# Three joints of an encoder layer: all-engine meetings taken out, memory dealt out anew, loads moved ahead

### What does this kernel compute?

```python
h = rms_norm(x); q, k, v, cq, ckv, kr = split(h @ w_in)
o_a = dilated_attention(q, k, v, positions)     # 8 heads of 64, three (window, dilation) branches
q_b = [rms_norm(cq) @ w_q_up, roped]; k_b, v_b = rms_norm(ckv) @ w_kv_up, k_pe = rope(kr)
o_b = dense_attention(q_b, k_b, v_b)            # 4 heads of 128 + 64, all 4096 keys
x = x + concat(rms_norm(o_a), rms_norm(o_b)) @ w_out
x = x + cross_attention(rms_norm(x), rms_norm(mem)) @ w_mo        # 256 memory tokens
x = x + (silu(hf @ w_gate) * (hf @ w_up)) @ w_down                # hf = rms_norm(x), width 2816
out = rms_norm(x)
```

### What does the change do?

The three meetings of all engines are removed, and single waits on semaphores stand where a tile's bytes or banks are taken over. The tiles of all stages get new places in on-chip memory, 1 KB more in all. k, q and the first v of pair 0 load during block 7 of the projection, whose tiles now come in the order q, k, cq, v, ckv, kr, pe. The latents and up-projection weights load during the last pair of dilated attention. The normalisation of that pair moves in among the up-projection's evictions, and inside the earlier pairs it comes sooner. The memory's keys move from the first to the second pair of dense attention, the casts of the FFN weights ahead of them, and the first mix, x and gains load at query block 10. The diff, cut to its core:

```diff
--- before.py
+++ after.py
...
-    acc = [view(W1 + i * 32768, [128, 2, S], F32) for i in range(2)]
-    Vt = [view(117504 + i * 8192, [128, 32, 128], BF16) for i in range(3)]
-    qT = [view(142080 + i * 16384, [128, S], BF16) for i in range(2)]
-    kT = [view(150272 + i * 16384, [128, S], BF16) for i in range(2)]
-    kL = {0: view(174848, [128, S], BF16), 1: view(183040, [128, S], BF16)}
-    Pt = [view(191232 + i * 2048, [128, 2, 512], BF16) for i in range(3)]
-    recA = view(197376, [128, 1024], F32)
-    oast = view(201472, [128, S], BF16)
-    OAT = 24576
...
+    acc = [view(51968, [128, 2, S], F32), view(155392, [128, 2, S], F32)]
+    kL = {1: view(84736, [128, S], BF16), 0: view(147200, [128, S], BF16)}
+    qT = [view(98048, [128, S], BF16), view(188160, [128, S], BF16)]
+    kT = [view(106240, [128, S], BF16), view(196352, [128, S], BF16)]
+    Pt = [view(114432 + i * 2048, [128, 2, 512], BF16) for i in range(3)]
+    Vt = {2: view(122624, [128, 32, 128], BF16), 1: view(130816, [128, 32, 128], BF16), 0: view(139008, [128, 32, 128], BF16)}
+    oast = [view(o_, [128, 1024], BF16) for o_ in (92928, 94976, 120576, 204544)]
+    recA = view(206592, [128, 1024], F32)
...
+    cqnT = view(51968, [128, 3, S], BF16)
+    kpeT = view(76544, [128, S], BF16)
+    ckvnT = view(98048, [128, 2, S], BF16)
...
+    mix = view(68352, [128, 8, 512], BF16)
...
+    X = [view(98048, [128, 4, D], F32), view(122624, [128, 4, D], F32)]
...
+    actT = [view(o_ + i * 1024, [128, 512], BF16) for o_, n_ in ((192256, 12), (115456, 3), (204544, 7)) for i in range(n_)]
...
-    TILES = ([("q", i) for i in range(4)] + [("k", i) for i in range(4)] + [("cq", i) for i in range(3)] + [("ckv", i) for i in range(2)]
-             + [("kr", i) for i in range(2)] + [("v", i) for i in range(4)] + [("pe", i) for i in range(4)])
...
+    TILES = ([("q", i) for i in range(4)] + [("k", i) for i in range(4)] + [("cq", i) for i in range(3)] + [("v", i) for i in range(4)]
+             + [("ckv", i) for i in range(2)] + [("kr", i) for i in range(2)] + [("pe", i) for i in range(4)])
...
-    END = {n: sem("end_" + n) for n in ("pe", "act", "dve", "pool", "sp")}
-    def phase_end(e, me, k):
-        e.drain().then_inc(END[me], 1)
-        for n, s_ in END.items():
-            if n != me:
-                e.wait_ge(s_, k)
...
             e.wait_ge(sem("tA"), 6 * b + 4)
             e.wait_ge(sem("tD"), 6 * b + 4)
             e.dma_start(out=k_d[:, :, blk512(b)], in_=kst[i]).then_inc(sem("kst%d" % i), 16)
+            if b == 7:
+                for n in ("qst", "kst"):
+                    for i_ in range(2):
+                        e.wait_ge(sem("%s%d" % (n, i_)), 64)
+                e.wait_ge(sem("xn"), 32)
+                load_qk(0)
             if b + 2 < 8:
                 load_x(b + 2)
             e.wait_ge(sem("tA"), 6 * b + 6)
             e.wait_ge(sem("tD"), 6 * b + 6)
             e.dma_start(out=v_d[b * 512:(b + 1) * 512, :].rearrange("(t p) c -> p t c", p=128), in_=vst[i]).then_inc(sem("vst%d" % i), 16)
+            if b == 7:
+                for i_ in range(2):
+                    e.wait_ge(sem("vst%d" % i_), 64)
+                e.wait_ge(sem("pj"), 7 * NTILE)
+                load_v(0, 0)
             e.wait_ge(sem("lat"), 5 * b + 5)
             e.wait_ge(sem("rope"), 3 * b + 3)
             e.dma_start(out=lat_d[:, :, blk512(b)], in_=lst[i]).then_inc(sem("lst%d" % i), 16)
             if b + 1 < 8:
                 load_cs(b + 1)
         for i in range(2):
-            for n in ("qst", "kst", "vst", "lst"):
-                e.wait_ge(sem("%s%d" % (n, i)), 64)
-        phase_end(e, "sp", 1)
...
+        e.wait_ge(sem("pj"), 8 * NTILE)
+        load_v(0, 1)
+        e.wait_ge(sem("dabs"), len(DISTS))
+        load_v(0, 2)
+        e.wait_ge(sem("rope"), 24)
+        e.wait_ge(sem("lat"), 40)
+        e.wait_ge(sem("lss"), 40)
         load_qk(1)
         for p in range(4):
+            if p == 3:
+                e.wait_ge(sem("S"), 144)
+                for b in range(4):
+                    bs = slice(b * 1024, (b + 1) * 1024)
+                    e.dma_start(out=ckvnT[:, :, bs], in_=lat_d[:, 3:5, bs]).then_inc(sem("lat%d" % b), 16)
             if p >= 1:
                 store_oa(p - 1, 0)
             if p < 3:
                 load_v(p + 1, 2)
             if p < 2:
                 load_qk(p + 2)
+        for b in range(4):
+            bs = slice(b * 1024, (b + 1) * 1024)
+            e.dma_start(out=cqnT[:, :, bs], in_=lat_d[:, 0:3, bs]).then_inc(sem("lat%d" % b), 16)
+        e.dma_start(out=kpeT, in_=lat_d[:, 5, :]).then_inc(sem("pel"), 16)
+        e.wait_ge(sem("S"), 176)
+        for p in range(2):
+            e.dma_start(out=qpe[p], in_=lat_d[:, 6 + p, :]).then_inc(sem("pel"), 16)
         for c in range(4):
             store_oa(3, c)
         for c in range(4):
             e.wait_ge(sem("oas%d" % c), 64)
-        phase_end(e, "sp", 2)
...
-        for b in range(4):
-            bs = slice(b * 1024, (b + 1) * 1024)
-            e.dma_start(out=cqnT[:, :, bs], in_=lat_d[:, 0:3, bs]).then_inc(sem("lat%d" % b), 16)
-            e.dma_start(out=ckvnT[:, :, bs], in_=lat_d[:, 3:5, bs]).then_inc(sem("lat%d" % b), 16)
-        e.dma_start(out=kpeT, in_=lat_d[:, 5, :]).then_inc(sem("pel"), 16)
-        for p in range(2):
-            e.dma_start(out=qpe[p], in_=lat_d[:, 6 + p, :]).then_inc(sem("pel"), 16)
-        e.wait_ge(sem("mkv"), 6)
-        for q in range(16):
-            if q < 8:
-                if q > 0:
-                    e.wait_ge(sem("wog"), q)
-                e.dma_start(out=wof, in_=w_out[:, q, :]).then_inc(sem("wof"), 16)
-            e.wait_ge(sem("ob"), q + 1)
-            e.dma_start(out=ob_d[:, 2 * (q // 8):2 * (q // 8) + 2, blk512(q % 8)], in_=obst[q % 2]).then_inc(sem("obs%d" % (q % 2)), 16)
-        for i in range(2):
-            e.wait_ge(sem("obs%d" % i), 128)
-        phase_end(e, "sp", 3)
...
-        load_mix(0)
-        load_x(0)
-        for gt, src in ((gmq, g_memq), (gff, g_ffn), (gfi, g_fin)):
+        for q in range(16):
+            if q == 8:
+                e.wait_ge(sem("mkv"), 6)
+            if q == 10:
+                e.wait_ge(sem("obs0"), 80)
+                load_mix(0)
+                load_x2(0)
+                e.dma_start(out=gmq, in_=bcast_row(g_memq)).then_inc(sem("gmq"), 16)
+            if q >= 8:
+                if q > 8:
+                    e.wait_ge(sem("wog"), q - 8)
+                e.dma_start(out=wof, in_=w_out[:, q - 8, :]).then_inc(sem("wof"), 16)
+            e.wait_ge(sem("ob"), q + 1)
+            e.dma_start(out=ob_d[:, 2 * (q // 8):2 * (q // 8) + 2, blk512(q % 8)], in_=obst[q % 2]).then_inc(sem("obs%d" % (q % 2)), 16)
+        e.wait_ge(sem("PV5"), 256)
+        e.wait_ge(sem("wbf"), 48)
+        load_x2(1)
+        e.dma_start(out=wd, in_=wd_bf).then_inc(sem("wd"), 16)
+        for gt, src in ((gff, g_ffn), (gfi, g_fin)):
             e.dma_start(out=gt, in_=bcast_row(src)).then_inc(sem("gains"), 16)
-        e.wait_ge(sem("wbf"), 48)
-        e.dma_start(out=wd, in_=wd_bf).then_inc(sem("wd"), 16)
-        load_x(1)
+        for i in range(2):
+            e.wait_ge(sem("obs%d" % i), 128)
         load_mix(1)
...
-        phase_end(e, "pool", 2)
+        e.wait_ge(sem("S"), 176)
         for hp in range(2):
             e.dma_start(out=wq[hp], in_=w_qup[:, :, hp * 512:hp * 512 + 256]).then_inc(sem("wup"), 16)
             e.dma_start(out=wkv[hp], in_=w_kvup[:, :, hp * 512:(hp + 1) * 512]).then_inc(sem("wup"), 16)
+        e.wait_ge(sem("S"), 192)
         e.dma_start(out=wmkv, in_=w_mkv).then_inc(sem("wmkv"), 16)
+        for dst, src in ((wg_bf, w_gate), (wu_bf, w_up)):
+            e.dma_start(out=dst.rearrange("p j c f -> (p j) (c f)"), in_=src.rearrange("p j c f -> (p j) (c f)")).then_inc(sem("wbf"), 16)
+        e.dma_start(out=wd_bf.rearrange("p j f -> (p j) f"), in_=w_down.rearrange("p j f -> (p j) f")).then_inc(sem("wbf"), 16)
         e.wait_ge(sem("mkv"), 6)
         e.dma_start(out=wmq, in_=w_mq).then_inc(sem("wm"), 16)
         e.dma_start(out=wmo, in_=w_mo).then_inc(sem("wm"), 16)
-        for dst, src in ((wg_bf, w_gate), (wu_bf, w_up)):
-            e.dma_start(out=dst.rearrange("p j c f -> (p j) (c f)"), in_=src.rearrange("p j c f -> (p j) (c f)")).then_inc(sem("wbf"), 16)
-        e.dma_start(out=wd_bf.rearrange("p j f -> (p j) f"), in_=w_down.rearrange("p j f -> (p j) f")).then_inc(sem("wbf"), 16)
         for c in range(8):
             e.wait_ge(sem("wof"), 16 * (c + 1))
             e.tensor_scalar(out=wo[:, c, :], in0=wof, scalar1=gc[:, 5 + c:6 + c], scalar2=None, op0=ALU.mult).then_inc(sem("wog"), 1)
-        phase_end(e, "pool", 3)
...
-                if 9 <= k <= 13:
-                    sums(b, k - 9)
+                if k in (9, 10, 11, 16, 17):
+                    sums(b, (9, 10, 11, 16, 17).index(k))
                 if b < 7 and k in (12, 14, 16, 18):
                     transposes(4 * (b + 1) + (k - 12) // 2)
```

(240 more changed lines are left out.)

### What does the profiler show before the change?

The page is one execution under the profiler, slowest core; times in us unless marked ns, Lnnn a source line. Parts: engine busy times, 40 slices in busy tenths (PEclk is TensorE's granted clock), DMA queues, the critical chain, the costliest instruction groups (busy, mean ns, idle before and its releaser), DMA issues.

```text
span 2860.4 us, 42033 instructions; the slowest of 8 cores (2824.8 to 2860.4 us)
## 1 busy us (share of the span) xinstructions
PE 2566.1 (90%) x14600; PEld 1113.2 (39%) x14600; DVE 1578.3 (55%) x1774; ACT 1363.8 (48%) x1787; POOL 258.9 (9%) x390
## 2 busy tenths in 40 slices
PE   5999969995699998999966999989989898998998
PEld 2444434442333333333323444444444343443443
DVE  6555534554299997899963534434444443434432
ACT  2344537775288886788854332333323233332321
POOL 0000001110000200000000111201011110201120
PEclk8788989997799999999987999999999999999999
DMA  9543254642599400000015323423151433314141
GB/s 215 146 128 105 94 128 77 118 69 69 152 117 112 84 23 16 5 5 8 8 44 177 104 74 111 126 96 111 38 169 60 128 109 96 115 48 141 60 138 62
DMA packets 148026, 263.36 MB, mean 92 GB/s; under 512 B 60128, under 2 KB 101088, under 8 KB 145248
## 3 DMA queue, kind: packets, MB, share of 16 engines
q0 software_dynamic: 37552, 120.09, 18.4%
q1 hardware_dynamic: 110272, 140.59, 17.6%
HBM read 240.18 MB, written 65.54 MB: 107 GB/s over the span
## 4 chain that ended last, share of the span: by engine, by line
PE 76%; DMA 9%; DVE 6%; issue 4%; ACT 4%; SPq 0%; ACTq 0%; DVEq 0%; POOL 0%; POOLq 0%
PE psum L907 11%; PE psum L884 9%; PE psum L892 9%; PE psum L582 8%; PE psum L704 7%; PE psum L679 6%; PE psum L684 4%; PE psum L796 4%; PE psum L603 3%; DVE arena L1399 2%; PE psum L578 2%; PE psum L814 2%; PE psum L858 2%; PE psum L624 2%; DMA arena<-x 2%
## 5 line engine op out<-in xcount | busy, mean ns | idle before, releaser
L1399 DVE TENSOR_TENSOR arena<-arena 128x2048 f32<-128x2048 f32 x240 | 555.9, 2316 | 46.6 <-ACT arena L1078 24.3
L1078 ACT ACTIVATE arena<-psum 128x1024 bf16<-128x1024 f32 x512 | 496.6, 1023 | 118.9 <-PE psum L684 112.7
L884 PE MATMUL psum<-arena 128*128 128x512 bf16 x1408 | 334.7, 381 | 6.0 <-DMA arena<-wu_bf 3.3
L1169 ACT ACTIVATE arena<-psum 128x512 f32<-128x512 f32 x176 | 105.0, 597 | 488.6 <-PE psum L884 485.6
L892 PE MATMUL psum<-arena 128*128 128x512 bf16 x1408 | 334.7, 381 | 0.0
L907 PE MATMUL psum<-arena 128*128 128x512 bf16 x1408 | 315.6, 379 | 11.2 <-DVE arena L1463 11.2
L1492 DVE SCALAR_TENSOR_TENSOR arena<-arena,psum 128x512 f32<-128x512 f32 x176 | 120.6, 685 | 291.7 <-ACT arena L1169 290.7
L679 PE MATMUL psum<-arena 128*128 128x512 bf16 x1024 | 266.9, 379 | 13.1 <-ACT arena L1078 10.4
L704 PE MATMUL psum<-arena 128*128 128x512 bf16 x1024 | 265.5, 381 | 11.2 <-ACT arena L1042 10.2
L582 PE MATMUL psum<-arena 128*128 128x512 bf16 x960 | 251.4, 425 | 10.7 <-DMA arena<-w_in 10.7
L1094 ACT ACTIVATE arena<-arena 128x1024 bf16<-128x1024 f32 x96 | 101.0, 1052 | 274.8 <-DVE arena L1475 130.8
(11 more groups left out here) (146 smaller groups left out, 2830.4 us busy)
## 6 DMA issues: line engine op xcount, KB each, us to landing
arena<-wg_bf POOLq DMA_DIRECT2D x176, 256.0 KB, 3.0
arena<-wu_bf POOLq DMA_DIRECT2D x176, 256.0 KB, 3.2
arena<-x SPq DMA_DIRECT2D x64, 512.0 KB, 9.0
out<-arena SPq DMA_DIRECT2D x32, 512.0 KB, 6.4
lat_d<-arena SPq DMA_DIRECT2D x8, 1024.0 KB, 6.7
wg_bf<-w_gate POOLq DMA_DIRECT2D x1, 5632.0 KB, 73.4
wu_bf<-w_up POOLq DMA_DIRECT2D x1, 5632.0 KB, 128.0
wd_bf<-w_down POOLq DMA_DIRECT2D x1, 5632.0 KB, 172.7
```

The costliest lines, as they stand in the source:

```text
L884: ins = e.matmul(out=ps[j % 2], lhsT=wgu[J % 3][:, 0, c, :], rhs=hgF[:, c, :], start=(c == 0), stop=(c == 7))
L1078: e.activation(out=PT5[G % 3][:, kt % 2, :], in_=psum[:, SLOT_OF[q, kt] % 3 * 1024:SLOT_OF[q, kt] % 3 * 1024 + 1024], func=AF.Exp, scale=S ...
L1399: e.tensor_tensor(out=accD, in0=accD, in1=PT5[G % 3].rearrange("p a b -> p (a b)"), op=ALU.add).then_inc(sem("ad"), 1)
```

### What were the times without the change?

| what | value |
|---|---|
| time, median of 3 runs (lowest to highest) | 2901.62 us (2835.36 to 3109.57) |
| the profiled execution: time, span of its slowest core | 2861.95 us, 2860.4 us |
| TensorE, VectorE, ScalarE, GpSimd busy | 90%, 55%, 48%, 9% |
| chain that ended last: TensorE, DMA, VectorE, ScalarE, issue | 76%, 9%, 6%, 4%, 4% |
| mean DMA rate over the span | 92 GB/s |
| TensorE granted clock, slowest core, of full speed | 0.942 |

### Faster or slower?

Run time went up by 1.7%.

| what | kernel before | changed kernel |
|---|---|---|
| median of all executions (4 each) | 2868.49 us | 2915.14 us |
| lowest | 2835.05 us | 2882.86 us |
| ratio, with its 95% interval | 1 | 1.0169 [1.0135, 1.0202] |
| the profiled execution, span of its slowest core | 2861.95 us, 2860.4 us | 2882.89 us, 2881.5 us |
| granted TensorE clock of that core | 0.942 | 0.950 |

The forecast was 2775 us, 86 us less; the kernel became 1.7% slower. The ratio leaves out executions in which the cores of a die ran at a lower clock, as the medians do not.

What follows compares the result with a forecast made beforehand. The prediction took TensorE, busy for 90% of the span, to bound the kernel. It summed 22 + 56 - 4 + 20 - 8 = 86 us off 2862 us, giving 2776 us, and said 2775 us, range 2735 to 2840 us.

Steps and rivals of the forecast that it cites:

- the three joints: Three places between stages where the chain stands still; the change was to save 22, 56 and 20 us there.
- the moved merges: Dilated attention's last merge moves in among the up-projection's evictions; estimated cost 4 us.
- the new order of the projection's tiles: With kr right before the rotary tiles, three rotations bunch at each block's end: 1 us stall in 8 blocks, 8 us.
- strongest way to the other side: Bunched rotations stall TensorE 32 us, merges with evictions cost 15 us; 51 us left, 2811 us; chance of within 2%: 0.12.
- joint one: Projection to dilated attention: 26.2 us behind a latent store and loads of k, q and v; 22 us saved.
- Joint two: Dilated to latent attention: TensorE's waits of 46.1 us for up-projection weights and 9.9 us for latents go; 56 us saved.
- Joint three: Latent attention to final stage: 21.0 us wait for stores and loads; first mix loaded at query block 10 saves 20 us.

### Why was the prediction wrong?

**The main cause.** The changed kernel is slower because the casts of the FFN weights now run where something on the critical path lies under them. They write 5632 KB three times and the last lands 176 us after its issue; 256 KB stores on the other queue take some 40 us each beside them, and 2.0 us without them. SyncE waits for four such stores before it loads the memory tokens; VectorE, in order, waits 125.2 us for the tokens, and ScalarE and TensorE stop behind it. Three interventions show it: with only the casts held back until the tokens had landed, the kernel took 2758.63 us at the lowest, 2.7% under the kernel before; with the casts left and only the token loads put ahead of the stores, 2762.21 us; with one cast of three left ahead, the wait was 15.5 us and the time 2776.42 us. The changed kernel took 2882.86 us at the lowest, 124 us more than with the casts held back, and VectorE's wait in it is 125.2 us.

**The step that failed: the sum charged nothing for the casts that the change moves ahead.** The forecast of 86 us saved added up what the change takes away at the three joints (22, 56 and 20 us) and took off 4 us for the moved merges and 8 us for the new order of the projection's tiles. The text of the prediction does not speak of the casts, though the diff puts 5632 KB three times ahead of the memory's loads and takes away the wait for the memory's keys that had kept them behind. The trace of before had the price: it shows output stores landing after 2.0 us where no cast ran and after 74.3 us beside the casts. To ask who waits for a load or a store issued while the casts run (172.7 us to the last landing there) would have found the memory tokens. The forecast's strongest way to the other side, rotations and merges that eat 35 us of the gain, named another cause, and even that one only for no change.

**The terms that the prediction did name came to 68 us of its 86.** They can be read without the stall by setting a core of the kernel before (core 5, span 2824.8 us) beside a core of the kernel with the casts held back (core 4, span 2758.8 us), and joint one beside the changed kernel, whose code is the same up to there. From block 1 of the projection to its end all of them had a granted clock of 1.00. The chain that ended last on core 5 of the kernel before:

```profile
83.17 17.27 PE psum L582 x80
...
347.85 0.66 PE psum L575 x3
...
371.99 0.37 PE psum L624 x2
...
722.30 0.46 PE psum L713 x8
...
1434.92 3.77 PE psum L693 x4
...
1531.30 3.57 PE psum L884 x8
```

On core 4 of the kernel with the casts held back:

```profile
667.02 0.89 PE psum L689 x8
...
1382.88 3.76 PE psum L719 x4
...
1466.45 3.57 PE psum L912 x8
```

- Joint one (projection to dilated attention), forecast as 22 us saved: from the projection's last matmul to the first product it was 23.5 us (348.51 to 371.99) and is 9.5 us in the changed kernel (363.71 to 373.22). 14.0 us are saved; the rest went to VectorE, below.
- The new order of the projection's tiles, forecast as 8 us: it costs 15.2 us, since the last matmul ends at 363.71 us in place of 348.51. A block's pitch went from 38.4 to 39.4 us (mean of six), so the bunched rotations, which VectorE computes and TensorE waits for, are the estimated 1 us a block (7 waits of TensorE, 6.6 us). The other 7.4 us lie in block 0, which ends at 90.54 us in place of 83.17: v's tiles now come up before their weights, the last to load, have landed, TensorE waits 10.3 us for them, and from 50 to 90 us its granted clock is 0.87 in place of 1.00. The prediction had priced only the rotations. Joint one as a whole brought nothing: the first product starts at 373.22 us, and did at 371.99 us.
- Joint two (dilated to dense attention), forecast as 56 us saved less 4 us for the merges: dilated attention's last product ends at 636.86 us in the kernel before and the up-projection at 722.30 us, 85.4 us; with the casts held back it is 638.44 to 667.91 us, 29.5 us. 56 us are saved with the merges in; this term was right.
- Joint three (dense attention to the final stage), forecast as 20 us: from the start of the last denominators to the first gate matmul it was 96.38 us (1434.92 to 1531.30) and is 83.57 us, 12.8 us saved. On the core from which the prediction was read this stretch of the kernel before took 103.16 us (1479.41 to 1582.57), 19.6 us more than with the casts held back; on that core the forecast holds, and why the cores differ by 7 us stays open.

14.0 - 15.2 + 56.0 + 12.8 = 67.6 us; the two spans differ by 66.0 us. The lowest times of the kernel before and of the one with the casts held back, run beside each other, differ by 74.6 us (2833.26 and 2758.63 us); where the other 9 us lie is not shown. The start of the sum was off as well: it set out from the profiled execution's 2862 us, whose slowest core had a granted clock of 0.86 in the projection (90 to 380 us) where four others had 0.96. The kernel before repeats at 2835 us.

### What carries over to other kernels?

When a change lets stages overlap, list what is issued in each stretch anew: every transfer that moves, who waits for a transfer beside it, and which in-order list that wait stands in; removing a meeting of the engines also removes the order that it gave for nothing. A bulk transfer that nobody waits for belongs behind the small loads of the stage that starts, or these loads ahead of it; either gave back 120 us or more here. Where the trace has the same small transfer with and without the bulk one (2.0 and 74.3 us), that pair of rows shows what it costs to put something under it.

### What did the runs show of the hardware?

**Two queues shared the DMA engines by packets, not by bytes or by need.** Beside the casts SyncE's queue moved 2.62 MB in 190 us at 4.1% of the engines' time, in packets of 2.6 KB on average (2.62 MB / 1008), while the casts' packets held 27 KB (19.40 MB / 720). From 700 to 800 us, when the chain above holds only the slow stores, the DMA view of the changed kernel has:

```profile
q0 software_dynamic: 353, 10.52, 96.8%
q1 hardware_dynamic: 353, 0.66, 1.9%
```

Each queue got through exactly 353 packets, with 16 times the bytes in one of them. By an estimate from these rows a packet of the casts held its engine for 4.4 us (96.8% of 16 engines for 100 us, over 353), and one of these went by for each packet of a store. The Trainium skill, in "DMA: Bandwidth & Descriptors", section "Queues, rings and completion order", says that a DMA engine takes turns between its queues a whole packet at a time. This trace agrees, with 353 packets of either queue; the order of the single packets is not shown.

**VectorE stops for GpSimd's copies, but not in every operation.** At joint one GpSimd copies keys, and VectorE's timeline of the changed kernel stretches beside it (start us, us, engine, line, operation, output<-input); GpSimd's timeline follows it:

```profile
358.86 0.26 DVE L1240 TENSOR_TENSOR arena<-arena 128x192 bf16<-128x192 bf16 x1 [3.94 <-ACT arena L973]
...
362.03 0.69 DVE L1286 TENSOR_TENSOR arena<-arena 128x512 bf16<-128x512 f32 x1
...
363.96 3.65 DVE L1240 TENSOR_TENSOR arena<-arena 128x192 bf16<-128x192 bf16 x1
...
368.14 0.67 DVE L1283 TENSOR_TENSOR arena<-psum,arena 128x512 f32<-128x512 f32 x1
368.91 2.70 DVE L1286 TENSOR_TENSOR arena<-arena 128x512 bf16<-128x512 f32 x1
```

```profile
363.87 3.63 POOL L519 COPY arena<-arena 128x4096 bf16<-128x4096 bf16 x1 [355.40 <-PE psum L589]
367.45 3.62 POOL L524 COPY arena<-arena 128x4096 bf16<-128x4096 bf16 x1
```

The mask (L1240), 0.26 us before, took 3.65 us and the sum of the rotation (L1286) 2.70 us in place of 0.69, ending 0.1 and 0.5 us after a copy; L1283, which has one operand in PSUM, took its usual 0.67 us in the middle of the second copy. That is part of what joint one did not give back: TensorE waited 4.3 us for that mask. The Trainium skill, in "SBUF — State Buffer", section "SBUF: two separate sides", says that VectorE and GpSimd share a pair of ports, that a VectorE operation with two inputs in SBUF contends for it with a GpSimd instruction that reads SBUF, and that whichever starts first holds it for its whole instruction while the other stands still. The trace agrees: the mask started 0.1 us after a copy of 3.63 us and took 3.65 us.
